# Delta rule: rows of betas through DRAM in place of a TensorE broadcast, and the keys' scales as column factors

## The chip, the cores and the metric

One Trainium2 chip, all 8 cores, one launch. Every core runs the same program on its own 64 of the 512 tokens, with the other tokens it needs in front of them. The metric is the device time in microseconds (us) of the slowest core.

## What is computed

A hybrid decoder layer: three kinds of heads (gated delta net, stick-breaking attention, attention over a memory), an output projection, and a layer of experts picked by product keys. The change lies in the gated delta net with its 8 heads. Cut to what matters:

```python
def l2_normalize(x):
    return x * lax.rsqrt(jnp.sum(jnp.square(x), axis=-1, keepdims=True) + RMS_EPS)

q = l2_normalize(q.astype(f32)) * HEAD_DIM ** -0.5
k = l2_normalize(k.astype(f32))
beta = jax.nn.sigmoid(gdn_b.astype(f32))

# gated_delta_rule_chunked, chunk by chunk
g = jnp.cumsum(g.reshape(B, H, N, C), axis=-1)
k_beta = k * beta[..., None]
v_beta = v * beta[..., None]
decay = jnp.exp(jnp.where(tril, g[..., :, None] - g[..., None, :], -jnp.inf))
lower = jnp.where(strict, jnp.einsum('bhnid,bhnjd->bhnij', k_beta, k) * decay, 0.0)
a_mat = lower + jnp.eye(C, dtype=f32)
u = lax.linalg.triangular_solve(a_mat, v_beta, ...)
w = lax.linalg.triangular_solve(a_mat, k_beta * jnp.exp(g)[..., None], ...)
# scan: v_new = u_c - w_c S ; o = (q_c exp(g)) S + qk_c v_new ; S = S exp(g_last) + (k_c exp(g_last - g))^T v_new
```

The kernel takes chunks of 128 tokens (4 blocks of one head), never divides the keys by their norms, and puts the factors where products of keys are scaled anyway. Entry (i, j) of `lower` needs beta of i, both inverse norms and the decay.

## The kernel before

The phases follow each other with a barrier between them: embedding, memory and stick-breaking attention, then `delta_net` (from about 253 us), then `mix_out` (output projection and LayerNorm) and `experts` (gathers of rows, to the end). In `delta_net` everything is written by hand for each engine's queue, with semaphores.

- **TensorE** (`pe`) holds the projections of all heads to come as one long stream of small matmuls. `fill(n)` issues the next n of them. In `turn(h)`, the delta rule of one head, the list `FILLS[h]` says how many stand between two steps that depend on VectorE. The steps: products of keys (L1228), transposed values (L1231), query-key products (L1236), seven levels of a blockwise triangular inverse (`lv`; L1246 and L1256, which wait for `s_x` and `s_prod` of VectorE), then the four chunks of the scan (L1264 to L1286). At the end of a head stand two fills, and between them `broadcast_betas(h + 1)`, the matmul of L1133: ones times a 128x512 tile that holds beta on diagonals, so that each partition gets the whole row of betas in PSUM bank 3.
- **VectorE** (`dve`) makes, at the end of a head, the log decays of the next (`decays`, L1458 and L1459), the small columns (`columns`, L1470 to L1473), the diagonal tile (L1475, `beta_row`, in the memory of `squares_k`), multiplies the decay by the keys' inverse norm (L1477), finishes the SiLU of the values (L1448), measures the outputs (`measure`, L1482 to L1487), and in the next `turn` copies the columns to `now` (L1517), splits pieces of weights (`lower`, L317), and builds `low_t` (L1522: products times decay; L1524: times bank 3). L1529 and L1530 start the inverse, L1557 turns it for level 1.
- **ScalarE** (`act`) takes projections out of PSUM, does tanh, squares with sums (`square`, L1344 to L1350), and in `exp_of_decays` issues the load of the next head's rows of the running log decay (`load_runs`, L1108) and then the exponential (L1365).
- **The rows of the running decay** go through DRAM: a matmul (L1308) puts them on 32 partitions, ScalarE copies them (L1406), SyncE stores them once (L1118) and each head loads its 4 rows of 128 to all partitions (`load_runs`). The first head's load is issued by SyncE, ahead of its queue of weight loads (L1121 on).
- **GpSimd** raises the sums of squares to the power -1/2 (`inv_norms`, L1698) and masks the decay for queries (L1703).

Of the kernel before, what the change touches and what calls it, by code (L numbers as in the profile page):

```python
# [26 lines left out]
P = 128  # L27
T = 512
# [34 lines left out]
G_RUN, G_BETA_HALF, G_NEG_BETA, G_BETA_EXP, G_TO_END, G_TOTAL = range(6)  # L63
G_KINDS = 6
# [929 lines left out]
def delta_net(core):  # L994
# [7 lines left out]
    with phase(nc) as ctx:  # L1002
# [18 lines left out]
        th, sq_q, sq_k = sb("th", [P, T]), sb("squares_q", [P, OWN]), sb("squares_k", [P, T])  # L1021

        beta_row = blocks(sq_k[:, :])
        log_run = sb("log_run", [P, T])
# [3 lines left out]
        C_RK, C_NEG_BETA, C_BETA_EXP, C_TO_END = range(4)  # L1028
        col, now = sb("col", [P, 4, TB]), sb("col_now", [P, 4, TB])
# [10 lines left out]
        run_rows = v_new[0:TB * GH, 0:P]  # L1040
# [13 lines left out]
        s_beta_row, s_beta_b = sem("beta_row"), sem("beta_broadcast")  # L1054
# [75 lines left out]
        def _(pe):  # L1130
            def broadcast_betas(h):
                pe.wait_ge(s_beta_row, h + 1)
                pe.matmul(bank[:, 3, :], core.ones[:, :], beta_row[:, :, :], start=True, stop=True).then_inc(s_beta_b, 1)  # L1133

# [87 lines left out]
            def turn(h):  # L1222
# [68 lines left out]
                if more:  # L1291
                    broadcast_betas(h + 1)
                    fill(next(places))
# [12 lines left out]
            pe.wait_ge(s_g_dve, 6)  # L1306
            flat = glog[:, :, :].rearrange("p b h -> p (b h)")
            pe.matmul(bank[0:TB * GH, 2, 0:P], flat, core.tri_le[:, :], start=True, stop=True).then_inc(s_g_sums, 1)  # L1308
# [7 lines left out]
            broadcast_betas(0)  # L1316
# [9 lines left out]
        def _(act):  # L1326
# [44 lines left out]
            def turn(h):  # L1371
# [8 lines left out]
                core.split_hi(act, later(h, K))  # L1380
                tanh(h + 1, Q)
# [24 lines left out]
            act.activation(run_rows, bank[0:TB * GH, 2, 0:P], ACT.Copy).then_inc(s_run_rows, 1)  # L1406
            act.preload_act_table_set("exp_and_others")
            act.wait_ge(s_g_dve, 14)
# [18 lines left out]
        def _(dve):  # L1427
# [805 lines left out]
```

## Time and profile before

| what | value |
|---|---|
| median of 3 runs (lowest, highest) | 1150.18 us (1149.67, 1219.97) |
| the profiled execution | 1148.8 us |
| its span on the slowest core | 1147.1 us |
| spans of the 8 cores | 1138.9 to 1147.1 us |
| TensorE matmul busy | 893.5 us, 78% |
| VectorE busy | 710.9 us, 62% |
| ScalarE busy | 241.6 us, 21% |
| GpSimd busy | 245.6 us, 21% |
| DMA | 239.74 MB, mean 209 GB/s |

Times of single instructions come from the profiled execution, counted in us from the start of its span. A share of busy time is a mean over phases with different limits. The busy time of TensorE's matmuls is modelled at their ends, so neighbours overlap; the distance between two starts is what a matmul takes of the queue.

### The profile page before, as it was taken

How to read it: one execution, taken by the hardware profiler on the slowest of the kernel's cores; microseconds unless marked ns; L12 is line 12 of the kernel's file. 1: busy time of each engine (PE TensorE's matmuls, PEld its weight loads, DVE VectorE, ACT ScalarE, POOL GpSimd, SP SyncE). 2: the span in 40 equal slices, each digit the busy share in tenths (PEclk: the TensorE clock that was granted, in tenths of full speed). 3: DMA queues.
4: the chain of work that ended last, by engine and by line, in shares of the span. 5: the costliest groups of instructions: out<-in, count | busy, mean ns of one | idle time of the engine just before them, and what ended most of it. 6: DMA issues, size and time to landing. Idle time of an engine off the chain costs nothing. (4 is left out here: it accounts for less than half of the span.)

```text
span 1147.1 us, 12289 instructions; the slowest of 8 cores (1138.9 to 1147.1 us)
## 1 busy us (share of the span) xinstructions
PE 893.5 (78%) x4678; PEld 651.4 (57%) x4678; DVE 710.9 (62%) x1420; ACT 241.6 (21%) x471; POOL 245.6 (21%) x225
## 2 busy tenths in 40 slices
PE   3898999999999999999999888995434644344544
PEld 2687888868888888888887566981111111001111
DVE  6862011115677767677676894866777686876556
ACT  4583221223121221212121331110101010110000
POOL 1001332240010101001010100554243443424300
PEclk9998999999999999999999899997766777666677
DMA  9814724403514243142436998699999999999995
GB/s 300 269 61 142 204 81 125 148 3 93 183 42 116 51 144 99 60 118 47 147 69 177 307 340 296 200 329 315 341 342 333 345 338 337 341 337 338 337 338 171
DMA packets 38507, 239.74 MB, mean 209 GB/s; under 512 B 5008, under 2 KB 9392, under 8 KB 9648
## 3 DMA queue, kind: packets, MB, share of 16 engines
q0 software_dynamic: 18432, 134.23, 34.6%
q1 hardware_dynamic: 16320, 102.89, 28.8%
q10 hardware_dynamic: 3696, 1.84, 1.9%
q8 instruction: 37, 0.61, 0.2%
q14 instruction: 22, 0.18, 0.1%
HBM read 238.40 MB, written 0.54 MB: 208 GB/s over the span
## 5 line engine op out<-in xcount | busy, mean ns | idle before, releaser
L1933 PE MATMUL bank<-w_raw,mixes 128*64 128x512 f32 x140 | 90.9, 789 | 107.3 <-ACT mixes L1978 75.9
L332 PE MATMUL bank<-act_hi,w_hi 128*128 128x512 f32 x384 | 165.2, 430 | 7.3 <-PEq L174 7.0
L332 PE MATMUL bank<-act_hi,w_lo 128*128 128x512 f32 x384 | 161.8, 421 | 0.0
L332 PE MATMUL bank<-act_lo,w_hi 128*128 128x512 f32 x384 | 161.2, 420 | 0.0
L358 PEld LDWEIGHTS bank<-act_own,w_raw 128*128 128x128 f32 x768 | 119.2, 190 | 15.7 <-issue 0.2
L1933 PEld LDWEIGHTS bank<-w_raw,mixes 128*64 128x64 f32 x140 | 22.5, 176 | 171.3 <-ACT mixes L1978 86.2
L1933 PE MATMUL bank<-act_hi_raw,mixes 128*64 128x512 f32 x84 | 59.9, 855 | 70.5 <-ACT mixes L1978 48.6
L358 PE MATMUL bank<-act_own,w_raw 128*128 128x64 f32 (+1 forms) x768 | 111.7, 259 | 0.0
L332 PEld LDWEIGHTS bank<-act_hi,w_hi 128*128 128x128 f32 x384 | 74.1, 193 | 19.9 <-issue 10.8
L332 PEld LDWEIGHTS bank<-act_hi,w_lo 128*128 128x128 f32 x384 | 73.9, 192 | 11.1 <-issue 1.0
L332 PEld LDWEIGHTS bank<-act_lo,w_hi 128*128 128x128 f32 x384 | 74.0, 193 | 10.2 <-issue 1.4
L1698 POOL TENSOR_TENSOR inv_norm<-sq_sum,half_neg 128x5 f32<-128x5 f32 x8 | 9.4, 1180 | 318.7 <-DVE sq_sum L1465 318.7
L1933 PEld LDWEIGHTS bank<-act_hi_raw,mixes 128*64 128x64 f32 x84 | 14.5, 189 | 111.0 <-issue 57.6
L2067 DVE SCALAR_TENSOR_TENSOR act_lo_raw<-act_lo_raw,h 128x2048 f32<-128x2048 f32 x21 | 48.2, 2296 | 29.9 <-DMA act_lo_raw<-in_peer_u,expert 29.8
L303 ACT ACTIVATE w_hi<-w_raw 128x2048 fp32r<-128x2048 f32 x33 | 63.3, 1917 | 15.3 <-PE bank L348 15.3
L2130 POOL DMA_INDIRECT w_raw<-in_peer_v,expert x35 | 47.8, 1365 | 83.3 <-DVE acc L2083 42.7
L1545 DVE TENSOR_TENSOR inv_t<-inv_t,bank 128x512 f32<-128x512 f32 x40 | 27.5, 688 | 47.6 <-PE bank L1256 47.5
L2067 DVE SCALAR_TENSOR_TENSOR w_hi_raw<-w_hi_raw,h 128x2048 f32<-128x2048 f32 x15 | 34.3, 2292 | 29.2 <-DMA w_hi_raw<-in_peer_u,expert 29.1
L2067 DVE SCALAR_TENSOR_TENSOR w_lo_raw<-w_lo_raw,h 128x2048 f32<-128x2048 f32 x14 | 32.1, 2292 | 30.9 <-DMA w_lo_raw<-in_peer_u,expert 30.9
L309 POOL TENSOR_TENSOR w_lo<-w_raw,w_hi 128x2048 fp32r<-128x2048 f32 x9 | 41.0, 4551 | 37.4 <-ACT w_hi L303 37.4
L1256 PEld LDWEIGHTS bank<-inv_t,v_new 128*128 128x128 f32 x320 | 43.1, 197 | 7.9 <-DVE v_new L1534 5.5
L2083 DVE SCALAR_TENSOR_TENSOR acc<-w_raw,weights,acc 128x1024 f32<-128x1024 f32 x35 | 44.8, 1281 | 4.4 <-DMA w_raw<-in_peer_v,expert 3.5
(362 smaller groups left out, 1713.0 us busy)
## 6 DMA issues: line engine op xcount, KB each, us to landing
w_raw<-in_w_gdn SPq DMA_DIRECT2D x32, 1024.0 KB, 9.6
w_raw<-in_w_att SPq DMA_DIRECT2D x16, 1024.0 KB, 8.0
w_raw<-in_w_out SPq DMA_DIRECT2D x12, 1024.0 KB, 11.7
w_raw<-in_w_mem_kv SPq DMA_DIRECT2D x8, 1024.0 KB, 11.9
w_raw<-in_peer_wq SPq DMA_DIRECT2D x6, 1024.0 KB, 14.9
act_lo_raw<-in_w_out SPq DMA_DIRECT2D x4, 1024.0 KB, 10.5
act_lo_raw<-in_peer_wq SPq DMA_DIRECT2D x4, 1024.0 KB, 14.5
act_hi_raw<-in_peer_wq SPq DMA_DIRECT2D x4, 1024.0 KB, 17.8
```

The source lines that it names most:

```text
L303: act.activation(self.parts(c)[0], self.slot(c), ACT.Copy).then_inc(self.s_hi, 1)
L309: eng.tensor_tensor(lo, self.slot(c), hi.bitcast(F32), ALU.subtract).then_inc(self.s_lo, PIECES)
L332: mm = pe.matmul(out, w, x, start=(m == 0), stop=(m == SPLIT_MM - 1))
L358: mm = pe.matmul(out, self.slot(c)[:, k * P:(k + 1) * P], x[:, k, :], start=(k == 0), stop=(k == PLAIN_MM - 1))
L1256: mm = pe.matmul(chunk(bank[:, 5, :], n), chunk(prod, n), chunk(inv_t, n), start=True, stop=True)
L1545: dve.tensor_tensor(inv_t[:, :], inv_t[:, :], bank[:, 5, :], ALU.add).then_inc(s_xt, 1)
L1698: pool.tensor_tensor(inv_norm[:, :], sq_sum[:, :], core.half_neg[:, :], ALU.pow).then_inc(s_inv_norm, 1)
L1933: mm = pe.matmul(bank[0:OWN, 4 + d, :], mixes[:, e % RING, :], cols(V_PLACES[e % V_SLOTS][0], d), start=False, stop=(e == STEPS - 1))
L2067: dve.scalar_tensor_tensor(out=x, in0=x, scalar=1.0, in1=h1[:, :], op0=ALU.mult, op1=ALU.mult, accum_out=dots[:, e:e + 1]).then_inc(s_dot, 1)
L2083: dve.scalar_tensor_tensor(out=acc[:, some], in0=V_PLACES[e % V_SLOTS][0][:, some], scalar=weights[:, e:e + 1], in1=acc[:, some], op0=ALU. ...
L2130: pool.indirect_dma_start(tile, None, dram[table], bass.IndirectOffsetOnAxis(ap=expert[:, e:e + 1], axis=0)).then_inc(landed[e % len(place ...
```

## The change

1. The gates' betas, made once for all heads, are transposed by TensorE next to the rows of the running decay (one more transpose behind L1308, for which TensorE now waits for three more VectorE steps), copied by ScalarE with the sign turned, and stored in the same, now twice as wide, DRAM tensor by the same DMA. SyncE waits for both copies.
2. Each head's rows of betas are loaded to all partitions like those of the decay (`load_betas`). For head 0 SyncE issues it behind `load_runs(sp, 0)`; for the next ones ScalarE does, in `turn(h)` between `split_hi` and tanh of the queries, after a wait for `s_low` of head h.
3. `broadcast_betas` (L1133) and the diagonal tile (L1475) are gone, with their semaphores. The two fills around the broadcast become one of the same sum. L1524 multiplies by `beta_row` in SBUF.
4. The decay is multiplied by the square of the inverse norm (one side's norm had been in the broadcast betas), so that keys on the value side stay unscaled: `k_beta` takes the head's own gate column, `k_end` takes to-end times the square, `v_beta` takes beta times the norm itself (sum times inverse norm). `columns` has five small instructions as before, but none is waited for ahead of L1477 except the square and the root. The copy `now` (L1517) is gone.
5. `squares_k` shares the memory of `th`; `beta_row` has its own. The gates' chain has one small VectorE step less.

```diff
-FILLS = [[6] + [8, 7] * 6 + [4] + [3, 4, 3, 4, 3, 4, 3] + [2, 2]] * (GH - 2)
-FILLS += [[6] + [8, 7] * 6 + [2] + [1] * 7 + [1, 0], [3] + [6, 6] * 5 + [8, 7] + [4] + [3] * 7 + [0]]
+FILLS = [[6] + [8, 7] * 6 + [4] + [3, 4, 3, 4, 3, 4, 3] + [4]] * (GH - 2)
+FILLS += [[6] + [8, 7] * 6 + [2] + [1] * 7 + [1], [3] + [6, 6] * 5 + [8, 7] + [4] + [3] * 7 + [0]]
...
-        beta_row = blocks(sq_k[:, :])
-        log_run = sb("log_run", [P, T])
+        sq_k = th
+        log_run, beta_row = sb("log_run", [P, T]), sb("beta_row", [P, T])
...
+        def rows_of(part, h):
+            return dram["run_rows"].rearrange("(b h) (a p) -> a h b p", h=GH, a=2)[part, h].partition_broadcast(P)
+
         def load_runs(eng, h):
-            rows = dram["run_rows"].rearrange("(b h) p -> h b p", h=GH)[h]
-            eng.dma_start(log_run[:, :].rearrange("p (b n) -> p b n", b=TB), rows.partition_broadcast(P)).then_inc(s_log_run, 16)
+            eng.dma_start(blocks(log_run[:, :]), rows_of(0, h)).then_inc(s_log_run, 16)
+
+        def load_betas(eng, h):
+            eng.dma_start(blocks(beta_row[:, :]), rows_of(1, h)).then_inc(s_beta_row, 16)
...
-            sp.wait_ge(s_run_rows, 1)
-            sp.dma_start(dram["run_rows"], run_rows).then_inc(s_run_kept, 16)
+            sp.wait_ge(s_run_rows, 2)
+            sp.dma_start(dram["run_rows"], v_new[0:TB * GH, 0:2 * P]).then_inc(s_run_kept, 16)
             sp.wait_ge(s_run_kept, 16)
             load_runs(sp, 0)
+            load_betas(sp, 0)
...
-            def broadcast_betas(h):
-                pe.wait_ge(s_beta_row, h + 1)
-                pe.matmul(bank[:, 3, :], core.ones[:, :], beta_row[:, :, :], start=True, stop=True).then_inc(s_beta_b, 1)
...
                 fill(next(places))
-                if more:
-                    broadcast_betas(h + 1)
-                    fill(next(places))
...
-            pe.wait_ge(s_g_dve, 6)
+            pe.wait_ge(s_g_dve, 9)
...
+            pe.transpose(bank[0:TB * GH, 2, P:2 * P], gbeta[:, :, :].rearrange("p b h -> p (b h)"), core.ident[:, :]).then_inc(s_g_sums, 1)
...
             fill(AHEAD)
-            broadcast_betas(0)
...
                 core.split_hi(act, later(h, K))
+                act.wait_ge(s_low, h + 1)
+                load_betas(act, h + 1)
                 tanh(h + 1, Q)
...
             act.activation(run_rows, bank[0:TB * GH, 2, 0:P], ACT.Copy).then_inc(s_run_rows, 1)
+            act.activation(beta_rows, bank[0:TB * GH, 2, P:2 * P], ACT.Copy, scale=-1.0).then_inc(s_run_rows, 1)
...
-                chain.link(dve.tensor_scalar(col[:, C_RK, :], inv_norm[:, 0:TB], 0.5, None, ALU.mult))
-                for c, k in ((C_NEG_BETA, G_NEG_BETA), (C_BETA_EXP, G_BETA_EXP), (C_TO_END, G_TO_END)):
-                    chain.mark(dve.tensor_tensor(col[:, c, :], column(k, h), col[:, C_RK, :], ALU.mult))
-                chain.wait()
-                dve.tensor_tensor(beta_row[:, :, :], over_blocks(core.ident[:, :]), over_columns(col[:, C_NEG_BETA, :]), ALU.mult).then_inc(s_beta_row, 1)
+                chain.mark(dve.scalar_tensor_tensor(out=col[:, C_SQUARE, :], in0=inv_norm[:, 0:TB], scalar=0.25, in1=inv_norm[:, 0:TB],
+                                                    op0=ALU.mult, op1=ALU.mult))
+                chain.link(dve.tensor_tensor(col[:, C_ROOT, :], sq_sum[:, 0:TB], inv_norm[:, 0:TB], ALU.mult))
+                chain.mark(dve.tensor_tensor(col[:, C_TO_END, :], column(G_TO_END, h), col[:, C_SQUARE, :], ALU.mult))
+                chain.mark(dve.tensor_tensor(col[:, C_VALUE, :], column(G_BETA, h), col[:, C_ROOT, :], ALU.mult))
                 dve.wait_ge(s_exp, h + 1)
-                dve.tensor_tensor(blocks(decay[:, :]), blocks(decay[:, :]), over_columns(col[:, C_RK, :]), ALU.mult).then_inc(s_decay, 1)
+                dve.tensor_tensor(blocks(decay[:, :]), blocks(decay[:, :]), over_columns(col[:, C_SQUARE, :]), ALU.mult).then_inc(s_decay, 1)
...
-                chain.mark(dve.tensor_copy(now[:, :, :], col[:, :, :]))
...
-                dve.wait_ge(s_beta_b, h + 1)
-                dve.tensor_tensor(low_t[:, :], low_t[:, :], bank[:, 3, :], ALU.mult).then_inc(s_low, 1)
+                dve.wait_ge(s_beta_row, 16 * (h + 1))
+                dve.tensor_tensor(low_t[:, :], low_t[:, :], beta_row[:, :], ALU.mult).then_inc(s_low, 1)
```

## Rows read from the trace of the kernel before

**Rows 1.** The page's strip: busy tenths in 40 slices of the span.
```profile
PE   3898999999999999999999888995434644344544
...
DMA  9814724403514243142436998699999999999995
```

**Rows 2.** Busy time by stretch: one steady head, the last head.
```profile
539.00:588.00 49.00, 48.65 (x315) 41.60 (x314) 35.57 (x80) 9.36 (x22) 3.83 (x4) 1.00 0.37 92
...
637.00:700.00 63.00, 53.80 (x250) 37.48 (x249) 49.68 (x95) 16.34 (x10) 0.54 (x1) 0.95 0.99 328
```

**Rows 3.** Waits of TensorE's weight loads, 295 to 640 us: total, times, longest.
```profile
PEld bank L1246 <- DVE inv L1557: 2.3, 6, 0.4
```

**Rows 4.** Timeline, a steady head, the inverse's first level: start, us, engine, line.
```profile
492.33 0.71 DVE L1557 STREAM_TRANSPOSE inv<-inv_t 128x512 f32<-128x512 f32 x1
...
492.56 0.48 PE L332 MATMUL bank<-act_lo,w_hi 128*128 128x512 f32 x1
...
493.10 1.16 PE L1246 MATMUL bank<-inv,low_t 128*128 128x128 f32 x8
```

**Rows 5.** Timeline, just before that, around the end of the head.
```profile
485.22 0.63 ACT L1365 ACTIVATE decay<-decay 128x512 f32<-128x512 f32 x1 [2.96 <-DVE decay L1459]
...
485.53 0.69 DVE L1475 TENSOR_TENSOR squares_k<-ident,col 128x512 f32<-128x512 f32 x1
...
486.14 0.68 DVE L1477 TENSOR_TENSOR decay<-decay,col 128x512 f32<-128x512 f32 x1
...
486.74 0.68 DVE L1448 SCALAR_TENSOR_TENSOR y_kv<-th,y_kv 128x512 f32<-128x512 f32 x1
486.74 1.07 PE L1133 MATMUL bank<-squares_k,ones 128*128 128x512 f32 x2
...
487.88 0.40 PE L332 MATMUL bank<-act_lo,w_hi 128*128 128x512 f32 x1
...
488.11 0.16 DVE L1517 COPY col_now<-col 128x16 f32<-128x16 f32 x1
488.12 1.05 PE L1228 MATMUL bank<-y_kv 128*128 128x128 f32 x8
488.18 0.14 DVE L1518 COPY q_scale_now<-q_scale 64x1 f32<-64x1 f32 x1
...
489.44 0.68 DVE L1522 TENSOR_TENSOR low_t<-bank,decay 128x512 f32<-128x512 f32 x1
```

**Rows 6.** Timeline of the phase's start: gate sums, first load, first squares.
```profile
269.26 0.41 PE L1308 MATMUL bank<-tri_le,glog 128*32 128x128 f32 x2
...
269.60 0.41 PE L1309 MATMUL bank<-glog,tri_le 128*128 128x32 f32 x2
...
271.44 0.39 SPq L1108 DMA_DIRECT2D log_run<-run_rows  x1
...
281.03 0.26 ACT L1358 ACTIVATE exp_run<-log_run 128x64 f32<-128x64 f32 x1 [2.69 <-DMA log_run<-run_rows]
...
281.58 0.19 PEld L1148 LDWEIGHTS bank<-ones,squares_q 128*64 128x64 f32 x2 [0.17 <-ACT squares_q L1344]
```

**Rows 7.** Timeline around the start of the last head.
```profile
630.72 0.63 ACT L1365 ACTIVATE decay<-decay 128x512 f32<-128x512 f32 x1 [2.55 <-DVE decay L1459]
...
632.60 0.68 DVE L1448 SCALAR_TENSOR_TENSOR y_kv<-th,y_kv 128x512 f32<-128x512 f32 x1
...
633.40 0.97 PEld L1228 LDWEIGHTS bank<-y_kv 128*128 128x128 f32 x8 [0.77 <-issue]
```

**Rows 8.** The 8 loads of decay rows, L1108, all heads.
```profile
DMA to landing us min/median/max: 7.9/8.9/11.8
```

**Rows 9.** Busy time by stretch, last head; the clock is third from the end.
```profile
644.00:646.00 2.00, 0.79 (x2) 0.69 (x3) 1.93 (x6) 0.00 (x0) 0.00 (x0) 0.85 1.06 319
646.00:648.00 2.00, 2.00 (x8) 1.71 (x8) 0.36 (x1) 0.76 (x1) 0.00 (x0) 0.50 1.24 287
648.00:650.00 2.00, 2.00 (x11) 1.67 (x9) 1.07 (x2) 1.16 (x1) 0.00 (x0) 0.80 0.72 258
```

More of the change, by code:

```diff
@@ L60 @@
 SLOTS = RAW + 12
-G_RUN, G_BETA_HALF, G_NEG_BETA, G_BETA_EXP, G_TO_END, G_TOTAL = range(6)
-G_KINDS = 6
+G_RUN, G_BETA, G_BETA_EXP, G_TO_END, G_TOTAL = range(5)
+G_KINDS = 5
 U_MK, U_MV = range(2)
@@ L1020, in delta_net @@
         y_q, y_z, y_kv = sb("y_q", [P, OWN]), sb("y_z", [P, OWN]), sb("y_kv", [P, 2, T])
-        th, sq_q, sq_k = sb("th", [P, T]), sb("squares_q", [P, OWN]), sb("squares_k", [P, T])
-        beta_row = blocks(sq_k[:, :])
-        log_run = sb("log_run", [P, T])
+        th, sq_q = sb("th", [P, T]), sb("squares_q", [P, OWN])
+        sq_k = th
+        log_run, beta_row = sb("log_run", [P, T]), sb("beta_row", [P, T])
         decay, decay_le, exp_run = sb("decay", [P, T]), sb("decay_le", [P, OWN]), sb("exp_run", [P, OWN])
         k_sums, sq_sum, inv_norm = sb("k_sums", [P, TB]), sb("sq_sum", [P, TB + 1]), sb("inv_norm", [P, TB + 1])
-        C_RK, C_NEG_BETA, C_BETA_EXP, C_TO_END = range(4)
-        col, now = sb("col", [P, 4, TB]), sb("col_now", [P, 4, TB])
+        C_SQUARE, C_ROOT, C_VALUE, C_TO_END = range(4)
+        col = sb("col", [P, 4, TB])
         q_scale, q_scale_now = sb("q_scale", [OWN, 1]), sb("q_scale_now", [OWN, 1])
@@ L1038, in delta_net @@
         ab_t = v_new[0:4 * GH, :]
-        run_rows = v_new[0:TB * GH, 0:P]
+        run_rows, beta_rows = v_new[0:TB * GH, 0:P], v_new[0:TB * GH, P:2 * P]
         o = sb("gdn_o", [OWN, P])
@@ L1053, in delta_net @@
         s_run_rows, s_run_kept, s_log_run = sem("run_rows"), sem("run_rows_kept"), sem("log_runs_loaded")
-        s_beta_row, s_beta_b = sem("beta_row"), sem("beta_broadcast")
+        s_beta_row = sem("betas_loaded")
         s_diff, s_exp, s_exp_run, s_decay, s_decay_le = sem("log_decay"), sem("decay_exp"), sem("run_exp"), sem("decay"), sem("decay_masked")
@@ L1304, in _ @@
             project(0, K, (SPLIT_MM // 4, SPLIT_MM))
-            pe.wait_ge(s_g_dve, 6)
+            pe.wait_ge(s_g_dve, 9)
             flat = glog[:, :, :].rearrange("p b h -> p (b h)")
-            pe.matmul(bank[0:TB * GH, 2, 0:P], flat, core.tri_le[:, :], start=True, stop=True).then_inc(s_g_sums, 1)
+            pe.matmul(bank[0:TB * GH, 2, 0:P], flat, core.tri_le[:, :], start=True, stop=True)
+            pe.transpose(bank[0:TB * GH, 2, P:2 * P], gbeta[:, :, :].rearrange("p b h -> p (b h)"), core.ident[:, :]).then_inc(s_g_sums, 1)
             pe.matmul(bank[:, 3, 0:TB * GH], core.tri_le[:, :], flat, start=True, stop=True).then_inc(s_g_sums, 1)
@@ L1406, in _ @@
             act.activation(run_rows, bank[0:TB * GH, 2, 0:P], ACT.Copy).then_inc(s_run_rows, 1)
+            act.activation(beta_rows, bank[0:TB * GH, 2, P:2 * P], ACT.Copy, scale=-1.0).then_inc(s_run_rows, 1)
             act.preload_act_table_set("exp_and_others")
-            act.wait_ge(s_g_dve, 14)
+            act.wait_ge(s_g_dve, 13)
             act.activation(gx[:, :, :], gx[:, :, :], ACT.Exp).then_inc(s_g_act, 1)
@@ L1562, in turn @@
                         dve.wait_ge(s_turned_k, h + 1)
-                        dve.tensor_tensor(blocks(k_beta[:, :]), blocks(bank[:, 6, :]), over_columns(now[:, C_BETA_EXP, :]), ALU.mult).then_inc(s_taken, 1)
+                        dve.tensor_tensor(blocks(k_beta[:, :]), blocks(bank[:, 6, :]), over_columns(column(G_BETA_EXP, h)), ALU.mult).then_inc(s_taken, 1)
                     if not more:
@@ L1572, in turn @@
                     if lv == 1:
-                        dve.tensor_tensor(blocks(k_end[:, :]), blocks(bank[:, 6, :]), over_columns(now[:, C_TO_END, :]), ALU.mult).then_inc(s_taken, 1)
+                        dve.tensor_tensor(blocks(k_end[:, :]), blocks(bank[:, 6, :]), over_columns(col[:, C_TO_END, :]), ALU.mult).then_inc(s_taken, 1)
                         dve.wait_ge(s_turned_v, h + 1)
-                        dve.tensor_tensor(blocks(v_beta[:, :]), blocks(bank[:, 7, :]), over_columns(column(G_BETA_HALF, h)), ALU.mult).then_inc(s_taken, 1)
+                        dve.tensor_tensor(blocks(v_beta[:, :]), blocks(bank[:, 7, :]), over_columns(col[:, C_VALUE, :]), ALU.mult).then_inc(s_taken, 1)
                         if h:
@@ L1659, in _ @@
             link(dve.tensor_tensor(gbeta[:, :, :], gbeta[:, :, :], core.real[:, :].unsqueeze(2).to_broadcast([P, TB, GH]), ALU.mult))
-            link(dve.tensor_scalar(kind(G_BETA_HALF), gbeta[:, :, :], 0.5, None, ALU.mult))
-            link(dve.tensor_scalar(kind(G_NEG_BETA), gbeta[:, :, :], -1.0, None, ALU.mult))
+            link(dve.tensor_copy(kind(G_BETA), gbeta[:, :, :]))
             dve.wait_ge(s_g_sums, 3)
@@ L2227 @@
     dram = {name[3:]: nc.dram_tensor(name, v.shape, F32, kind="ExternalInput").ap() for name, v in maps[0].items()}
-    dram["run_rows"] = nc.dram_tensor("run_rows", (TB * GH, P), F32).ap()
+    dram["run_rows"] = nc.dram_tensor("run_rows", (TB * GH, 2 * P), F32).ap()
     dram["out"] = nc.dram_tensor("out", (OWN, D), F32, kind="ExternalOutput").ap()
```

## The prediction

> **What bounds the kernel now.** I read the page's strip first: TensorE is at nine tenths through the middle of the span, and from there to the end the DMA engines are [rows 1]. So the changed phase belongs to TensorE and the last third to transfers. Next, the busy time by stretch. A steady head takes 49 us and TensorE is busy for 48.65 of them, VectorE for 35.57; in the last head TensorE is busy for 53.8 of 63 us and the DMA engines for 0.99 [rows 2]. By that view whatever leaves TensorE's queue shortens a head by its whole length. The third view is the list of waits, and it has one small entry that matters more than its size: six times, once in each of heads 1 to 6, TensorE's weight load waits for L1557, the turned inverse of level 1 [rows 3]. The matmul ahead of it started at 492.56 [rows 4], and one of its kind gives the queue on after 0.24 us (487.88 to 488.12) [rows 5], so TensorE could have begun L1246 at 492.80; it began at 493.10, just behind the end of L1557 at 493.04 [rows 4]. TensorE already comes 0.3 us too early there. The steady head is thus set by a loop of two parts: TensorE's queue from level 1 to the last chunk of the scan, and from there VectorE's run through columns, decay, SiLU, measure, two split pieces, `low_t` and the start of the inverse. The broadcast stands beside the second part, where VectorE comes last.
>
> The end follows what delta_net does: the last weights and the experts' rows are fetched once slots are free and experts are chosen, both behind TensorE's stream and the last head. I take a shift of the last head to be a shift of the end.
>
> **The change part by part.**
>
> *The broadcast.* In a steady head L1133 starts at 486.74 and L1228 at 488.12, with two filling matmuls of 0.24 us between: 1.38 - 0.48 = 0.90 us [rows 5]. Eight broadcasts are 7.2 us of TensorE's queue. That is what is removed, not what is gained.
>
> *VectorE at a head's end.* The diagonal tile starts at 485.53 and the decay's product at 486.14, so 0.61 us goes. But that product also needs the exponential on ScalarE, which runs from 485.22 to 485.85 [rows 5]. Nothing in the change moves it: the load issued ahead of it stays. The five small instructions keep their number; before, they were done by 485.53, so they don't come last. The product can start at about 485.88, 0.26 us earlier than 486.14. The copy `now` gives its distance to the next instruction, 488.11 to 488.18, 0.07 us [rows 5]. So `low_t` (L1522) starts 0.33 us earlier, at 489.11. L1524 reads SBUF in place of PSUM; instructions with two 128x512 operands take 0.68 to 0.69 us whether one is PSUM (L1522) or none is (L1475, L1477) [rows 5], so nothing.
>
> *What a steady head gains.* TensorE comes to L1228 0.90 us earlier, at 487.22; the values' SiLU then ends at 487.16 (486.74 - 0.26 + 0.68), so it starts at once, or some hundredths later, with no cover left. The products of keys are done long before VectorE reaches `low_t`. At level 1 VectorE's inverse is there at 492.71, TensorE at 491.90. L1246 starts at about 492.77 in place of 493.10. The head is 0.33 us shorter and TensorE stands 0.9 us there instead of 0.3. The other five boundaries into heads 1 to 6 have the same distances within 0.05 us: 6 x 0.33 = 2.0 us. The bounds of this term are nothing and the whole 0.90 us, 0 to 5.4 us in all; I take the value because both waits are read off directly.
>
> *Head 0.* Its VectorE part waits for TensorE, so the 0.9 us of a broadcast counts in full. Against it: the transpose of the betas moves 128 columns through TensorE like L1308, which takes 0.34 us to the next start (269.26 to 269.60); ScalarE's copy, SyncE's wait for the second copy and hence the first load of decay rows are later by this and by a second small copy, together 0.5 us. The load is waited for: `exp_run` at 281.03 is released by it, the squares of the queries follow, and TensorE's L1148 waits for them [rows 6]. So TensorE is late by 0.5 us there, not by the sum of both delays, as the wait takes up the 0.34 us. The higher count on `s_g_dve` costs nothing, as VectorE has those small steps behind it long before TensorE comes there through a projection. Net gain 0.4 us; bounds 0.9 and, if the load gets slower, a loss (below).
>
> *The last head.* The fills ahead of it are few, and TensorE's L1228 waits 0.77 us, until the SiLU that starts at 632.60 has ended at 633.28 [rows 7]. The exponential ends at 631.35 [rows 7], the columns at the same time, so here the full 0.6 us of the diagonal tile is gained: decay at 631.38, SiLU's end at 632.66. TensorE without the broadcast is ready before that. Gain 0.6 us.
>
> *Edits at nothing.* ScalarE's wait for `s_low` and issue of `load_betas` stand behind `split_hi` in the middle of a head, long after `low_t`; behind them waits the tanh of the queries, which has to wait for VectorE's convolution anyhow; the same load's issue takes 0.39 us on SyncE [rows 6]. The seven loads have over 30 us before use against 7.9 to 11.8 us of landing [rows 8], and DMA has room at 0.37 [rows 2]. Head 0's betas are issued some 23 us before L1524 reads them. The weight loads behind them in SyncE's queue come later by at most one such load; VectorE's pieces of the first of them then end later too, but VectorE stands idle for 4.7 us ahead of head 0's `low_t` by the list of waits, and that covers it. `squares_k` in the memory of `th` adds no wait, as the square comes after the SiLU that read it.
>
> **Sum.** 2.0 + 0.4 + 0.6 = 3.0 us. The profiled execution would go from 1148.8 us to 1145.8. The median of the runs lies 1.4 us above that execution; taken from it, 1150.2 - 3.0 = 1147.2 us, 0.26% less. A measurement of this kernel tells about 2% from no change, so this is no change by that measure.
>
> **The rivals.**
>
> *A. TensorE's queue decides alone.* If the wait at level 1 were an artefact of records (it is only 0.31 us long), all 7.2 us would count, less 0.5: 6.7 us, 1143.5 us. For it speaks the busy share of 48.65 in 49 us [rows 2]; against it that the matmul starts 0.06 us after L1557 in each of six heads. Chance 0.13.
>
> *B. Slower: the first load of decay rows lands late.* The betas' load of the same size and shape stands directly behind it in SyncE's queue. Were both served side by side, the first would take up to as long again, 8.9 us by the median landing [rows 8]; TensorE waits at L1148 for all of it [rows 6]. From 3 us on it eats the gain; at 6 us the time is 1153.2 us. Against it: that load now has three weight loads of 1 MB behind it in the same queue and lands at 281.0, 9.6 us after its issue, 0.7 us above the median [rows 6, 8]. Chance 0.12.
>
> *C. Slower: the clock falls in the new gap.* In the last head TensorE was busy 0.79 us of 2, and in the next 2 us its granted clock is 0.50, that is 1.2 GHz, with 0.80 after that [rows 9]: one such fall costs 2 x (0.15 + 0.50 + 0.20) = 1.7 us. Were each of the six new gaps of 0.9 us to bring one, that is 10.2 us, net 7 us slower, 1157.4 us. Against it: the gaps of now, a third as long, leave the clock at 1.00 [rows 2], and 0.9 us is less than the idle time ahead of the fall. Chance 0.04. The Trainium skill (TensorE: Matmul & The Clock Gate, Part 1: The HAM clock gate) has the throttled clock as the default, released by activity and lost again when TensorE idles; by that rule a change that turns a full queue into one with gaps can lose more than it removes, and the trace agrees in the last head alone.
>
> *D. The gain doesn't reach the end.* The DMA engines are full from before the last head on [rows 1, 2]. If the fetches were one backlog that begins at a fixed time, a shorter phase would only be waited out: 1150 us. Against it: slots are freed by TensorE's progress, so the backlog begins earlier too. The last stage also varies by itself by a us or so. Chance 0.11.
>
> **How the numbers follow.** My forecast holds with 0.60, at 1147.2 us (1145.5 to 1148.7 by its own bounds of the hundredths per head and the runs' spread). The range takes in A, D and the part of B up to 6 us: 1143.0 to 1152.5 us. Faster by over 2% would need 23 us, three times all that is removed: 0.01. Slower by over 2% is C doubled, or something unseen in the gathers: 0.03. Within 2%: 0.96.
>
> **What would show it.** The profile of the changed kernel should have L1246 of level 1 waiting for VectorE's turned inverse, 0.9 us in each of heads 1 to 6, so TensorE's busy time in a steady head falls by about 0.9 us but its length by only 0.33 us (48.7 to 48.35); the product with the decay starting 0.03 us behind the exponential; L1228 of head 0 at about 293.5, that of the last head about 3 us earlier than 633.4; the granted clock at 1.00 through the heads. The prediction is wrong if the level-1 wait doesn't grow, if the first decay load lands more than a us later, or if the experts' stage takes another length.

## The result and the profile after

The changed kernel takes 1157.4 us (median of 22 runs, 1155.2 to 1221.1) against 1150.2 us (22 runs) of the kernel before. The ratio is 1.0055 with a 95% interval of 1.0030 to 1.0079: slower by 0.55%, some 6.3 us (the two medians stand 7.1 us apart). I had forecast 1147.2 us with a range up to 1152.5. The time is outside the range and on the other side. The ratios leave out the executions in which the cores of one die ran at a much lower clock, but milder ones of the kind remain in them, most of all on the chip of the last two experiments (e11_fills2 and e12_other_queue), whose intervals are wide for that reason.

In the strip of the changed kernel (TensorE's busy tenths, its granted clock in tenths of full speed, and the DMA engines' share, 40 slices) one slice of the phase, the eleventh, from 289 to 318 us, has a clock of 0.7:

```profile
PE   3898999998999999999999789995533544433554
...
PEclk9898999998799999999999999998766678666667
DMA  9814624401553352525426999599999999999995
```

The list of TensorE's waits (total, times, longest) from 240 to 640 us has the forecast wait at level 1, L1254, and above it one that was not in the list of before at all:

```profile
PE bank L1156 <- ACT squares_q L1349: 6.0, 1, 6.0
PE bank L1291 <- DVE v_new L1605: 3.0, 9, 0.7
PE bank L1254 <- DVE inv L1564: 2.8, 6, 0.5
```

(L1291, in the scan, waited as long before: 3.0 us, 9 times on the same core.) On all eight cores the wait at L1156 is 5.9 to 6.5 us long. The timeline of the phase's start, which answers to [rows 6], shows how it comes about; L1156 is the L1148 of before, L1115 the first load of decay rows, L1119 the betas' load, L1363 the exponential of the decay rows:

```profile
270.83 0.41 PE L1313 MATMUL bank<-tri_le,glog 128*32 128x128 f32 x2
...
271.17 0.29 PE L1314 MATMUL bank<-ident,gbeta 128*32 128x128 f32 x1
...
271.29 0.31 PE L1315 MATMUL bank<-glog,tri_le 128*128 128x32 f32 x2
...
271.94 0.34 SPq L1129 DMA_DIRECT2D run_rows<-v_new  x1
...
273.47 0.39 SPq L1115 DMA_DIRECT2D log_run<-run_rows  x1
...
273.90 0.51 SPq L1119 DMA_DIRECT2D beta_row<-run_rows  x1
...
282.64 0.60 PE L1150 MATMUL bank<-ident,y_kv 128*128 128x128 f32 x4
...
288.78 0.26 ACT L1363 ACTIVATE exp_run<-log_run 128x64 f32<-128x64 f32 x1 [8.54 <-DMA log_run<-run_rows]
...
289.24 0.37 PE L1156 MATMUL bank<-ones,squares_q 128*64 128x1 f32 x2 [6.00 <-ACT squares_q L1349]
```

The load was issued at 273.47 and its data released ScalarE at 288.78: 15.3 us. Before, the same load landed 9.6 us after its issue [rows 6]; core for core it took 5.6 to 8.2 us longer now. The table of DMA issues of this stretch (KB each, us to landing) has it with its neighbours:

```profile
w_raw<-in_w_gdn SPq DMA_DIRECT2D x3, 1024.0 KB, 34.4
log_run<-run_rows SPq DMA_DIRECT2D x1, 256.0 KB, 15.3
beta_row<-run_rows SPq DMA_DIRECT2D x1, 256.0 KB, 26.6
```

What TensorE's six idle microseconds bring with them stands in the busy time by stretch (PE first, the clock third from the end, then the DMA share and GB/s):

```profile
282.00:284.00 2.00, 1.24 (x8) 0.83 (x6) 0.59 (x1) 0.00 (x0) 0.00 (x0) 1.00 0.17 19
284.00:286.00 2.00, 0.00 (x0) 0.00 (x0) 0.00 (x0) 0.00 (x0) 0.00 (x0) 0.95 0.27 23
286.00:288.00 2.00, 0.00 (x0) 0.00 (x0) 0.00 (x0) 0.00 (x0) 0.00 (x0) 0.50 0.11 25
288.00:290.00 2.00, 0.76 (x4) 0.75 (x5) 0.82 (x2) 1.22 (x9) 0.00 (x0) 0.50 0.62 57
290.00:296.00 6.00, 6.00 (x31) 6.00 (x30) 3.69 (x12) 0.70 (x3) 1.21 (x1) 0.50 0.36 47
296.00:302.00 6.00, 5.69 (x17) 4.63 (x18) 1.35 (x3) 1.37 (x3) 0.98 (x2) 0.50 0.61 181
302.00:304.00 2.00, 2.00 (x10) 1.68 (x10) 0.00 (x0) 0.67 (x1) 0.00 (x0) 0.79 0.95 352
304.00:306.00 2.00, 2.00 (x14) 1.74 (x13) 0.72 (x2) 1.39 (x2) 0.00 (x0) 1.00 0.65 154
```

The granted clock drops to 0.50, that is 1.2 GHz, and stays there for the 16 us from 286 to 302, although TensorE is busy throughout from 290 on. The DMA engines move only 19 to 25 GB/s meanwhile. On this core they are busy for a share of 0.11 to 0.27; on core 2 it is 0.57 to 1.00 from 274 to 286 us, at 16 to 26 GB/s up to 284. The low rate is common to the cores, the low share is not.

An account by milestones, core 5 in both kernels, with TensorE's first matmul of the keys' products (L1228, now L1236) as the mark of a head:

| stretch | before, us | after, us | difference | forecast |
|---|---|---|---|---|
| start to the gate sums (L1308, now L1313) | 269.2 | 270.8 | +1.6 | 0 |
| to the mark of head 0 | 24.68 | 36.04 | **+11.4** | -0.4 |
| head 0 to head 7, marks | 339.6 | 337.1 | -2.5 | -2.6 |
| mark of head 7 to the output projection (L1794, now L1800) | 64.0 | 62.5 | -1.4 | 0 |
| from there to the end | 448.2 | 449.0 | +0.8 | 0 |

The lines add up to the spans of this core, 1145.7 and 1155.5 us. In the first line only TensorE's higher count on `s_g_dve` was changed, and L1313 starts without a wait on all eight cores; over the cores its start lies at 266.6 to 269.9 us before and at 268.4 to 270.8 after. The -1.4 us goes with dips of the clock in the last head, two before and one after. Both I put down to the spread between executions; that is not shown. Core 7 has +11.0 and -2.4 us in the second and third lines. The heads, then, gained what was forecast. The stretch ahead of them lost more than four times as much. On all eight cores it takes 35.7 to 36.3 us now.

The steady head answers to [rows 4, 5]; L1370, L1485, L1456, L1236, L1529, L1564 and L1254 are the L1365, L1477, L1448, L1228, L1522, L1557 and L1246 of before:

```profile
497.25 0.63 ACT L1370 ACTIVATE decay<-decay 128x512 f32<-128x512 f32 x1 [2.96 <-DVE decay L1467]
...
497.92 0.69 DVE L1485 TENSOR_TENSOR decay<-decay,col 128x512 f32<-128x512 f32 x1 [0.40 <-ACT decay L1370]
...
498.53 0.68 DVE L1456 SCALAR_TENSOR_TENSOR y_kv<-th,y_kv 128x512 f32<-128x512 f32 x1
...
499.36 1.13 PE L1236 MATMUL bank<-y_kv 128*128 128x128 f32 x8
...
501.16 0.68 DVE L1529 TENSOR_TENSOR low_t<-bank,decay 128x512 f32<-128x512 f32 x1
...
503.87 0.48 PE L332 MATMUL bank<-act_lo,w_hi 128*128 128x512 f32 x1
...
504.04 0.71 DVE L1564 STREAM_TRANSPOSE inv<-inv_t 128x512 f32<-128x512 f32 x1
504.81 0.97 PEld L1254 LDWEIGHTS bank<-inv,low_t 128*128 128x128 f32 x8 [0.78 <-DVE inv L1564]
```

TensorE is busy for less of a steady head: 48.65 of 49 us before [rows 2], 48.26 now, so its idle time grew from 0.35 to 0.74 us.

```profile
547.00:596.00 49.00, 48.26 (x314) 41.29 (x312) 35.20 (x80) 9.35 (x22) 4.28 (x5) 1.00 0.37 98
```

### The profile page after: what moved, and what is told of

The parts are those of the page before. It is cut to its first block and busy times, and to the rows that moved or that the text cites. A ratio compares the mean times of both kernels' runs of the same rounds, so it can differ in the third digit from the quotient of the medians.

```text
span 1155.5 us, 12251 instructions; the slowest of 8 cores (1149.4 to 1155.5 us)
## 1 busy us (share of the span) xinstructions
PE 893.4 (77%) x4663; PEld 652.6 (56%) x4663; DVE 704.8 (61%) x1403; ACT 241.5 (21%) x472; POOL 246.7 (21%) x225
## 5 line engine op out<-in xcount | busy, mean ns | idle before, releaser
L358 PEld LDWEIGHTS bank<-act_own,w_raw 128*128 128x128 f32 x768 | 123.3, 197 | 16.0 <-issue 0.2
L358 PE MATMUL bank<-act_own,w_raw 128*128 128x64 f32 (+1 forms) x768 | 115.6, 266 | 0.0
L332 PEld LDWEIGHTS bank<-act_hi,w_hi 128*128 128x128 f32 x384 | 74.7, 195 | 18.8 <-issue 9.4
L2136 POOL DMA_INDIRECT w_raw<-in_peer_v,expert x35 | 53.1, 1519 | 80.2 <-DVE acc L2089 42.0
L2073 DVE SCALAR_TENSOR_TENSOR w_hi_raw<-w_hi_raw,h 128x2048 f32<-128x2048 f32 x15 | 34.3, 2295 | 29.7 <-DMA w_hi_raw<-in_peer_u,expert 29.7
L1984 ACT ACTIVATE mixes<-both,weights 128x64 f32<-128x64 f32 x64 | 17.0, 337 | 145.1 <-DVE weights L2081 145.1
```

The source lines that it names most:

```text
L332: mm = pe.matmul(out, w, x, start=(m == 0), stop=(m == SPLIT_MM - 1))
L358: mm = pe.matmul(out, self.slot(c)[:, k * P:(k + 1) * P], x[:, k, :], start=(k == 0), stop=(k == PLAIN_MM - 1))
L1984: act.activation(mixes[:, e % RING, :], core.both[:, 0:OWN], ACT.Copy, scale=weights[:, e:e + 1]).then_inc(s_mix, 1)
L2073: dve.scalar_tensor_tensor(out=x, in0=x, scalar=1.0, in1=h1[:, :], op0=ALU.mult, op1=ALU.mult, accum_out=dots[:, e:e + 1]).then_inc(s_dot, 1)
L2136: pool.indirect_dma_start(tile, None, dram[table], bass.IndirectOffsetOnAxis(ap=expert[:, e:e + 1], axis=0)).then_inc(landed[e % len(place ...
```

## The experiments

Two theories first. **L, the layout:** the DRAM tensor is now twice as wide, so the four rows of a head, which one load spreads over all partitions, lie 8 KB apart instead of 4 KB, and that makes every such load slow. **N, the neighbour:** the load of the betas, right behind it in SyncE's queue, shares the engines with it (my rival B). Each experiment is a change to the changed kernel unless it says otherwise.

**e1_separate.** The betas get a DRAM tensor of their own, so both tensors have the old row distance; the second load stays where it is.

```diff
-            return dram["run_rows"].rearrange("(b h) (a p) -> a h b p", h=GH, a=2)[part, h].partition_broadcast(P)
+            return dram[("run_rows", "beta_rows")[part]].rearrange("(b h) p -> h b p", h=GH)[h].partition_broadcast(P)
...
-            sp.dma_start(dram["run_rows"], v_new[0:TB * GH, 0:2 * P]).then_inc(s_run_kept, 16)
+            sp.dma_start(dram["run_rows"], run_rows).then_inc(s_run_kept, 16)
+            sp.dma_start(dram["beta_rows"], beta_rows).then_inc(s_run_kept, 16)
...
```

> The changed kernel with the betas in a DRAM tensor of their own, so that both tensors have rows of 512 bytes as before, and one more small store. Everything else as changed; head 0's betas still go directly behind the decay rows in SyncE's queue. Theory L (the layout: in the twice as wide tensor the four rows of a head stand 8 KB apart in place of 4 KB, and that makes each broadcast load slow, alone or not): the loads land in 6 to 10 us again, TensorE's wait at the squares of the queries falls from 6 us to under 1 us, the clock stays up, and the time is 1146 to 1148 us. Theory N (the neighbour: the second load behind the first in one queue delays the first): landing of head 0's decay rows stays at 15 us, the wait at 6 us, the time at 1157 us.

Measured: 1145.95 us against 1149.03, ratio 0.9975 (0.9965 to 0.9986). The first load lands after 7.7 to 11.7 us, and TensorE waits at most 0.8 us at the squares on seven of eight cores (2.7 us on core 4). With the neighbour still there, the kernel is no longer slower, and what is left, a gain of 0.25% or 2.9 us, comes near the sum that I had forecast for the change (3.0 us). Not every core is free of loss, though. On core 4 the load took 11.7 us, and the wait of 2.7 us made the mark of head 0 some 8 us later than on the other cores (32.7 us behind the gate sums, elsewhere 23.9 to 24.7), with the clock at 0.50 behind it. On cores 2 and 6 head 0 took 50.9 and 50.7 us, on the others 47.3 to 48.5. The closeness to 3.0 us is in part luck.

**e2_late.** The layout as changed, but the betas of head 0 are issued by ScalarE only after the decay rows have landed.

```diff
             load_runs(sp, 0)
-            load_betas(sp, 0)
...
             exp_of_runs(0)
+            act.wait_ge(s_run_kept, 16)
+            load_betas(act, 0)
             square(0)
```

> The changed kernel with head 0's betas loaded by ScalarE only when head 0's decay rows have landed, so that nothing of its kind stands behind them. Layout of the DRAM tensor as changed. Theory L: decay rows still land after 12 to 14 us, TensorE waits 3 to 5 us at the squares of the queries and its clock falls, 1153 to 1156 us. Theory N: they land after 9 to 10 us, no wait, 1146 to 1148 us.

Measured: 1157.62 us against 1149.03, 1.0072 (1.0055 to 1.0089). The decay rows, now with no load of betas behind them, take 14.5 to 16.0 us to land, and TensorE waits 5.5 to 7.0 us. The neighbour is not what makes the landing 15 us; theory N is refuted as the cause of the loss. The time is above the 1156 us that I had expected at most, as the wait was longer than the 3 to 5 us allowed for.

**e3_wide.** The kernel before, with its DRAM tensor twice as wide and the right half unused: no betas in it, no other edit but the store that fits it.

```diff
-            rows = dram["run_rows"].rearrange("(b h) p -> h b p", h=GH)[h]
+            rows = dram["run_rows"].rearrange("(b h) (a p) -> a h b p", h=GH, a=2)[0, h]
...
-    dram["run_rows"] = nc.dram_tensor("run_rows", (TB * GH, P), F32).ap()
+    dram["run_rows"] = nc.dram_tensor("run_rows", (TB * GH, 2 * P), F32).ap()
...
```

> The kernel before with nothing but its DRAM tensor twice as wide: the store fills the left half, the loads read it, the right half is never touched. Theory L: its eight loads land in 12 to 15 us in place of 6 to 10; head 0's makes TensorE wait 3 to 5 us at the squares of the queries, the clock falls after it, and the kernel is 5 to 9 us slower than before. Theory N: nothing changes, 1150 us.

Measured: 1160.23 us against 1149.03, 1.0095 (1.0079 to 1.0112), 10.9 us slower, more than the 5 to 9 us expected. The list of TensorE's waits and the busy time by stretch, core 0, show the same picture as the changed kernel:

```profile
PE bank L1148 <- ACT squares_q L1344: 5.8, 1, 5.8
```
```profile
284.00:286.00 2.00, 0.00 (x0) 0.00 (x0) 0.00 (x0) 0.00 (x0) 0.00 (x0) 0.81 0.35 24
286.00:288.00 2.00, 0.00 (x0) 0.00 (x0) 0.00 (x0) 0.25 (x2) 0.00 (x0) 0.50 0.97 160
288.00:296.00 8.00, 7.49 (x35) 7.28 (x35) 5.22 (x14) 1.89 (x12) 1.20 (x1) 0.50 0.86 357
```

The width alone makes the loss. That it is larger than the changed kernel's fits: here nothing is gained in the heads. Against e2_late, which has the changed heads and the same slow first load and was measured beside it, e3_wide takes 2.6 us more (1160.23 against 1157.62), which is what the heads gain (2.5 us).

**e7_size.** The kernel before with a tensor twice as long instead (32 KB, rows at the old distance); load and store use its first half.

```diff
-    dram["run_rows"] = nc.dram_tensor("run_rows", (TB * GH, P), F32).ap()
+    dram["run_rows"] = nc.dram_tensor("run_rows", (2 * TB * GH, P), F32).ap()
```

> The kernel before with a DRAM tensor of the same doubled size as in e3_wide (32 KB), but twice as long in place of twice as wide: rows of 512 bytes without gaps, the second half untouched, the four rows of a head 4 KB apart. If the distance of the rows makes the loads slow: landing 6 to 10 us, 1150 us. If the size or place of the tensor does: as e3_wide, 8 to 16 us and 1160 us.

Measured: 1149.28 us, 0.9998 (0.9988 to 1.0008), and head 0's load lands after 6.5 to 9.7 us. The size of the tensor does nothing; the distance of the rows is what counts.

**e8_near, e9_far.** The kernel before with the rows of a head 1 KB and 16 KB apart, in rows of 512 bytes as ever, with store and tensor to match.

```diff
+            rows = dram["run_rows"].rearrange("(h b) (a p) -> a h b p", h=GH, a=2)[0, h]     (e8_near)
+            rows = dram["run_rows"].rearrange("(b h) (a p) -> a h b p", h=GH, a=4)[0, h]     (e9_far)
```

> The kernel before with the rows of a head 1 KB apart in DRAM (ordered by head, each row of 512 bytes followed by a gap of 512), so that the packets stay at 512 bytes. If the distance decides and nearer is quicker: landing of 3 to 6 us. If only the size of the packets made e4_head_major quick: 6 to 10 us as before. Time 1149 to 1150 us either way, as before's wait for that load is short.

> The kernel before with the DRAM tensor four times as wide, so that the rows of a head stand 16 KB apart. If every doubling of the distance doubles the landing: 25 us or so, TensorE waits some 15 us or more, 1170 us. If 8 KB is already the worst: as e3_wide, 8 to 16 us and 1160 us.

Measured: 1150.57 us for e8_near, 1.0005 (0.9943 to 1.0067), and 1160.23 us for e9_far, 1.0087 (1.0057 to 1.0116). A faster load gains nothing in the kernel before, where TensorE waited 0.17 us for the squares behind it [rows 6]: the mark of head 0 comes 24.7 us behind the gate sums in both. 16 KB costs no more than 8 KB. The landings of the loads of decay rows, over the eight cores:

| rows of a head apart | kernel | median of a core's eight, us | head 0's, us | ratio of the time |
|---|---|---|---|---|
| 1 KB | e8_near | 3.2 to 5.8 | 4.4 to 6.5 | 1.0005 |
| 4 KB | before | 4.6 to 8.9 | 7.1 to 9.6 | 1 |
| 8 KB | e3_wide | 7.8 to 14.5 | 13.5 to 16.3 | 1.0095 |
| 16 KB | e9_far | 8.9 to 11.8 | 12.4 to 15.3 | 1.0087 |

Head 0's landings at 4 KB and at 8 KB don't overlap; the medians do, as on cores 6 and 7 the later loads are hardly slower at 8 KB (8.8 and 7.8 us, before 8.7 and 8.9).

The line of the loads on core 0 (minimum, median, maximum), first e8_near, then e3_wide:

```profile
DMA to landing us min/median/max: 3.1/3.2/6.4
```
```profile
DMA to landing us min/median/max: 10.0/11.3/15.5
```

**e4_head_major.** The changed kernel with the four rows of a head next to each other in DRAM, for decay and betas alike, so that a load reads 2 KB in one piece; it takes two stores that permute the rows.

```diff
-            return dram["run_rows"].rearrange("(b h) (a p) -> a h b p", h=GH, a=2)[part, h].partition_broadcast(P)
+            return dram["run_rows"].rearrange("a (h b) p -> a h b p", h=GH)[part, h].partition_broadcast(P)
...
+            sp.dma_start(dram["run_rows"][0].rearrange("(h b) p -> b h p", h=GH), run_rows).then_inc(s_run_kept, 16)
+            sp.dma_start(dram["run_rows"][1].rearrange("(h b) p -> b h p", h=GH), beta_rows).then_inc(s_run_kept, 16)
```

> The changed kernel with the rows of a head side by side in DRAM (decay rows and betas each 2 KB without a gap), two stores with rows of 512 bytes. Theory L: the distance of rows was the matter, so with none the loads land as fast as before the change or faster, 5 to 9 us, and the time is 1145 to 1148 us. Theory N: as the changed kernel, 1157 us.

Measured: 1144.26 us against 1149.03, 0.9957 (0.9943 to 0.9972). Head 0's decay rows land after 4.3 to 6.3 us, a steady head takes 48.36 us, and the mark of head 0 comes 23.9 us behind the gate sums on every core, 0.8 us earlier than before. This version is faster than both kernels of the study, by 0.43% or 4.9 us against the kernel before and somewhat more than the 1145 us expected at best.

**What the late load costs beyond its wait.** The wait is 6 us, the stretch lost 11.4. Two kernels try to take the parts away one by one. e6_warm adds 26 matmuls whose results nobody reads in the gap ahead of the squares, to keep TensorE busy:

```diff
             turn_keys(0)
+            for _ in range(26):
+                pe.matmul(bank[:, 5, 0:P], core.ident[:, :], core.ident[:, :], start=True, stop=True)
             square_sums(0)
```

> The changed kernel with 26 matmuls of no use (identity by identity, into a bank that is written anew later) in the 6 us in which TensorE waits for the squares of the queries. The wait is as long, but TensorE is not idle. If the idle time costs twice, once as a wait and once as about 13 us at 1.2 GHz behind it, the clock stays at 1.00 and 5 to 6 us come back: 1151 to 1152 us. If the fall of the clock costs nothing of its own: 1157 us.

Measured: 1157.01 us against 1149.67, 1.0064 (1.0047 to 1.0081). That is the time expected for the case that the fall of the clock costs nothing of its own, but the trace says otherwise. The clock stays up on core 7:

```profile
284.00:288.00 4.00, 4.00 (x38) 4.00 (x37) 0.00 (x0) 0.00 (x0) 0.00 (x0) 0.99 0.73 29
288.00:296.00 8.00, 7.68 (x61) 7.14 (x59) 5.56 (x15) 3.31 (x14) 1.47 (x2) 1.00 0.37 30
296.00:304.00 8.00, 7.93 (x53) 7.07 (x52) 0.31 (x2) 1.55 (x1) 0.71 (x2) 1.00 0.72 258
```

From the gate sums to the mark of head 0 it is 29.7 to 30.3 us on six cores in place of 35.7 to 36.3, so 5.4 to 6.6 us of some 11.4 were the clock's. (On cores 4 and 5 the clock still fell to 0.50, between 290 and 298 us, and it is 33.7 and 33.3 us.) But on cores 1, 2, 3, 5 and 7 head 0 then takes 51 to 55 us instead of 47.3, and the kernel is as slow as its slowest core. On core 6, whose head 0 takes 47.3 us, the gain is kept up to head 7: its mark comes 367.4 us behind the gate sums, where it was 372.8. e5_cover shows what comes up on the others. It moves the projection of Z and 12 fills ahead of the squares:

```diff
-            square_sums(0)
             project(0, Z)
-            fill(AHEAD)
+            fill(12)
+            square_sums(0)
+            fill(AHEAD - 12)
```

> The changed kernel with TensorE's order at the start of the phase altered: the Z projection of head 0 and 12 of the 31 fills stand ahead of the squares of the queries, so TensorE has 6 to 7 us of work while head 0's decay rows are on their way. The loads are as slow as in the changed kernel. If the loss lies wholly in TensorE's wait for the first load and what follows it, and the slow loads of the other heads cost nothing, then no wait and no fall of the clock: 1145 to 1148 us. If the slow loads also cost time elsewhere, 1152 us or more.

Measured: 1158.73 us against 1149.67, 1.0074 (1.0053 to 1.0095), the second of the two outcomes: the slow loads cost time elsewhere too. Its waits of TensorE and a line of ScalarE's timeline, core 7:

```profile
PE bank L1254 <- DVE inv L1565: 9.3, 7, 6.5
PE bank L332 <- ACT pre_z L1336: 3.4, 1, 3.4
```
```profile
304.37 1.91 ACT L303 ACTIVATE w_hi<-w_raw 128x2048 fp32r<-128x2048 f32 x1 [5.81 <-DMA w_raw<-in_w_gdn]
```

The first wait is not gone but moved: Z's copy out of PSUM stands on ScalarE behind the exponential that waits for the load, and costs TensorE 3.4 us. And a second delay comes to light. ScalarE can't split the weights at 298.6, as they haven't landed; VectorE's second split piece and its inverse stand behind that, and TensorE waits 6.5 us at level 1 of head 0 (2.9 to 6.5 us on seven cores, not on core 1). These weight loads stand in SyncE's queue behind the two slow loads. Their lines (minimum, median, maximum of the three) in the kernel before and in the changed kernel, core 5:

```profile
DMA to landing us min/median/max: 12.0/15.2/17.3
```
```profile
DMA to landing us min/median/max: 28.9/34.4/35.1
```

Part of this is in the issue: SyncE spends 15.9 us on the three of them, where it spent 5.3. In the changed kernel ScalarE waits 5.0 us for these weights on core 5, and TensorE waits 0.2 us at level 1 of head 0: the first delay hides the second. **e12_other_queue** is e5_cover with head 0's two loads issued by ScalarE instead:

```diff
-            sp.wait_ge(s_run_kept, 16)
-            load_runs(sp, 0)
-            load_betas(sp, 0)
...
+            act.wait_ge(s_run_kept, 16)
+            load_runs(act, 0)
+            load_betas(act, 0)
```

> e5_cover with head 0's two slow loads issued by ScalarE (behind the gates' exponentials) in place of SyncE, so that the weight loads stand in SyncE's queue without them. The two loads themselves stay slow. If the 6.5 us at level 1 of head 0 in e5_cover come from weight loads queued behind the slow loads, the weights land 12 to 18 us after issue again, ScalarE's split is in time, and the time is 1146 to 1149 us. If the slow loads hold up the weights by loading the DMA engines themselves, 1157 us as e5_cover.

Measured: 1175.22 us against 1170.76, 1.012 (0.993 to 1.031), undecided as a ratio; but the lowest of its four times is 1160.79 us, so the expected 1146 to 1149 us were missed. The weight loads (four issues) on core 7, first e5_cover, then this version, and this version's wait:

```profile
DMA to landing us min/median/max: 26.8/32.1/33.5
```
```profile
DMA to landing us min/median/max: 5.0/11.3/18.9
```
```profile
PE bank L332 <- ACT pre_z L1333: 10.2, 1, 10.2
```

The weights land in time: what had held them up was their place in the queue. The wait of 6.5 us at level 1 is gone and the head takes 47.3 us again, which alone would not show it, as head 0 also begins 8 us later here. For beside the weights the decay rows need 21.4 us instead of 15.3, and TensorE waits 10.2 us for what ScalarE does behind them. Of the versions tried, those that reorder only move the cost of the slow loads about; those that change the layout remove it.

**Can more of the 0.9 us be had?** e4_head_major leaves TensorE waiting at level 1, where the broadcast's time went. e10_fills moves three filling matmuls there, from ahead of the inverse's levels 2 to 4 as the kernel's `lv` counts them (the recorded texts say 3 to 5); e11_fills2 takes them from between the two matmuls of these levels instead.

```diff
-FILLS = [[6] + [8, 7] * 6 + [4]
+FILLS = [[9] + [8, 7] + [7, 7] * 3 + [8, 7] * 2 + [4]     (e10_fills)
+FILLS = [[9] + [8, 7] + [8, 6] * 3 + [8, 7] * 2 + [4]     (e11_fills2)
```

> e4_head_major with three fills of each steady head moved from levels 3, 4 and 5 of the inverse to the place ahead of level 1, where by the prediction TensorE waits 0.9 us for VectorE. If that wait is real and the loop is bound there, a head gets 0.6 to 0.7 us shorter and the kernel 3 to 4.5 us faster than e4_head_major: 1140 to 1141 us. If TensorE's queue alone sets the pace: no change, 1144 us.

> e10_fills again, but the three fills ahead of level 1 now come from between the two matmuls of levels 3, 4 and 5, where the product is ready 0.7 us before TensorE comes for it; in e10_fills they came from ahead of these levels, where the turned inverse is ready only 0.1 us before. If the loop is bound at level 1 and the place the fills were taken from was the fault, a steady head gets 0.5 to 0.6 us shorter than in e4_head_major and the kernel 3 to 4 us faster: 1140 to 1142 us. If something else sets the pace, 1144 us again.

Measured: e10_fills 1144.73 us, 0.9958 (0.9941 to 0.9974), no better than e4_head_major and short of the 1140 to 1141 us expected: the wait at level 1 falls from 2.8 us to nothing, but a head only from 48.36 to 48.20 us. That those levels had little time to give, as the text recorded for e11_fills2 has it (the turned inverse ready only 0.1 us ahead of TensorE), fits this. e11_fills2 is undecided by its time (1157.05 against 1170.76, 0.996 with 0.977 to 1.015); in its trace a head takes 47.65 us, 0.7 less than in e4_head_major and 1.05 less than before, and six of eight cores have spans of 1133.7 to 1138.3 us, where e4_head_major has 1134.5 to 1141.5. One of its four times, 1141.38 us, lies in the expected range. That it is the fastest version is likely and not shown.

## Why the prediction was wrong

*What bounds a steady head: right.* TensorE now stands 0.70 us at level 1: the matmul ahead of it gives the queue on at 503.87 + 0.24 = 504.11, and the load of L1254 starts at 504.81, 0.06 us behind the end of L1564. I had said 0.9 us. The product with the decay starts 0.04 us behind the exponential's end (forecast 0.03). From the exponential's start to `low_t` it is 3.91 us against 4.22 [rows 5], 0.31 less (forecast 0.33). A steady head is 0.31 us shorter, 48.39 against 48.70 us from mark to mark. Rival A would have given 0.90. From mark to mark the first head shows 0.81 less and the last 0.13 less, since in between the mark stands 0.48 us further ahead of `low_t` (1.80 us, before 1.32 [rows 5]); over all heads this cancels.

*The last head: right.* From the exponential's start to TensorE's L1236 it is 643.91 - 641.84 = 2.07 us against 633.40 - 630.72 = 2.68 us [rows 7], 0.61 less (forecast 0.6):

```profile
641.84 0.63 ACT L1370 ACTIVATE decay<-decay 128x512 f32<-128x512 f32 x1 [2.55 <-DVE decay L1467]
...
643.91 0.97 PEld L1236 LDWEIGHTS bank<-y_kv 128*128 128x128 f32 x8 [1.03 <-issue]
```

*Head 0's own costs: right in sum.* From the gate sums to the issue of the first load it is 2.64 us against 2.18 [rows 6], 0.46 more (forecast 0.5), though the added transpose takes 0.12 us of TensorE's queue (271.17 to 271.29) and not 0.34. With a quick load the term comes out above its 0.4 us: in e4_head_major the mark of head 0 is 0.8 us earlier.

*The step that failed* is the cost of the first load in the part on head 0, and with it the first sentence of the rival B. I let the load be later by 0.5 us, for one copy and one transpose, and took its landing from [rows 8], as if the row of a trace were good for a load whose source the change rearranges. The diff has the tensor at twice its width, so the same 256 KB are gathered from rows 8 KB apart; I read that line and gave it no cost. The load took 5.6 to 8.2 us longer, and the term that I had as a gain of 0.4 us became a loss of 11.4. e3_wide shows that the width alone does it, and e1_separate that without it the time is near my sum. Rival B had the right place and named a delay of the right length, but it made 1153.2 us of 6 us (already outside my range, which ended at 1152.5), 4.2 us short of the 1157.4 measured, and I argued it from a neighbour in the queue, which e2_late refutes. So its chance of 0.12 was about the wrong mechanism.

*The clock.* My rival C looked for the fall in the gaps of the heads, where it stayed at 1.00 as forecast. That C's time, 1157.4 us, is the measured one is chance. The fall came in the wait at the start instead: I priced B by its wait alone, 6 us, and not the 1.2 GHz behind it, which e6_warm puts at 5.4 to 6.6 us more on six cores. The profile of before had shown such a fall after an idle stretch [rows 9]. The Trainium skill (TensorE: Matmul & The Clock Gate, HAM oscillation — how this bites in real kernels) describes just this pair, a wait for a transfer that is followed by a slow stretch of matmuls; this trace agrees, with 0.50 from 286 to 302 us.

*Edits at nothing: one was wrong.* The seven later loads of betas and the wait for `s_low` cost nothing, though these loads take 18.8 to 24.2 us on core 5 and not 7.9 to 11.8: they have 35 us. But the weight loads behind head 0's loads did not come later "by at most one such load"; from issue to landing they took 17 to 19 us more, which the first wait happened to cover. The Trainium skill (DMA: Bandwidth & Descriptors, Queues, rings and completion order) has each DMA engine take the descriptors of one queue in order and turn between the queues that have work. Both halves are seen here, on core 7: weights behind the slow loads in SyncE's queue land after 26.8 to 33.5 us (e5_cover), with the slow loads in ScalarE's queue after 5.0 to 18.9 (e12_other_queue), and then the slow loads suffer (21.4 us in place of 15.3).

*Rival D: refuted.* The delay of the heads' start reached the end (the rest from the output projection on took 448.2 and 449.0 us), and in e1_separate and e4_head_major the gain did.

## What to carry to other kernels

A change of a buffer's shape in DRAM changes every transfer that reads it, also those that the change is not about; before a landing time is taken from the old trace, ask whether address distances and piece sizes are the same, and if the load is waited for, lay out what one load reads in one piece. A wait of some microseconds on TensorE costs more than itself, since the clock falls behind it, and what stands in the same DMA queue behind a slow load is late too, even where another wait hides it at first. A cover has to be checked past its first use: removing one of two overlapping delays gained nothing here on the slowest core, and that core is the time.

## What was not expected of the hardware

- A load that spreads four rows of 512 bytes over 128 partitions lands after 3.2 to 5.8 us with rows 1 KB apart, 4.6 to 8.9 at 4 KB, and 7.8 to 14.5 at 8 KB and more (medians of the cores, kernels without betas in the tensor), with the same number of packets of the same size, 512 of 512 bytes. That the distance decides is shown; what in the memory does it is not.
- After six idle microseconds the clock that TensorE was granted stayed at 0.50 for about 12 us of almost unbroken work (290 to 302 us: busy 11.69 of 12); in the last head of the kernel before it was back to 0.80 within 4 us [rows 9].
